# Attention stage: score units placed in pairs, value products issued for two steps at once, three transposed buffers

**Profile.** How to read it: one execution, slowest core, us unless ns; L and a number is a source line. 1 busy time by engine, 2 the same in 40 slices (tenths; PEclk the granted TensorE clock), 3 DMA queues, 4 the chain that set the end, 5 groups by cost and what they waited for, 6 DMA issues and landing times. The chain is left out here.

```text
span 5095.0 us, 78325 instructions
## 1 busy us (share of the span) xinstructions
PE 4347.4 (85%) x26505; PEld 2718.1 (53%) x26505; DVE 3499.8 (69%) x6644; ACT 3443.3 (68%) x6887; POOL 1619.9 (32%) x1358
## 2 busy tenths in 40 slices
PE   6777888777677786767689999989999999989999
PEld 3344444434343343434366777767777777754444
DVE  1277779888797898989477777787777778625111
ACT  1588888888787798872488888858788885520100
POOL 1345566667557757777210000000000000000000
PEclk8888889888788898978799999999999999999999
DMA  5211111100010111101421111011010010044422
GB/s 143 70 44 45 38 39 40 37 35 28 33 42 33 37 45 38 36 32 48 157 72 58 44 51 40 28 54 41 25 42 25 28 40 26 10 126 132 117 93 103
DMA packets 201975, 276.98 MB, mean 54 GB/s; under 512 B 50496, under 2 KB 134176, under 8 KB 201056
## 3 DMA queue, kind: packets, MB, share of 16 engines
q1 hardware_dynamic: 198624, 271.81, 16.9%
q10 hardware_dynamic: 2960, 0.17, 0.0%
HBM read 156.73 MB, written 114.16 MB: 53 GB/s over the span
## 5 line engine op out<-in xcount | busy, mean ns | idle before, releaser
L596 PE MATMUL bank<-w,x 128*128 128x512 f32 (+1 forms) x2848 | 1258.6, 598 | 19.2 <-DVE w L941 12.8
L1043 DVE TENSOR_SCALAR_CACHE_REDUCE ties<-score,cand 128x512 int8<-128x512 f32 (+13 forms) x448 | 1110.6, 2479 | 122.1 <-POOL score L917 106.7
L596 PEld LDWEIGHTS bank<-w,x 128*128 128x128 f32 x2848 | 576.9, 206 | 608.6 <-issue 549.7
L807 ACT ACTIVATE act_junk<-score,a_cand,a_sign 128x384 int8<-128x384 f32 (+13 forms) x420 | 879.4, 2094 | 14.0
L614 PE MATMUL bank<-kiT,qi 128*128 128x512 f32 (+3 forms) x1136 | 396.5, 489 | 450.5 <-ACT relu L737 244.9
L1834 DVE CUSTOM_DVE_ANT_0 row<-bank,mask 128x512 f32<-128x512 f32 (+3 forms) x1024 | 622.6, 639 | 181.6 <-PE bank L1573 180.3
L1540 POOL TENSOR_TENSOR near_bias<-table,mask 128x2048 f32<-128x2048 f32 (+1 forms) x32 | 129.5, 4047 | 1767.8 <-DVE part L1834 1751.4
L1768 ACT ACTIVATE pT<-bank 128x512 f32<-128x512 f32 (+2 forms) x704 | 368.4, 523 | 428.5 <-PE bank L1589 426.6
L1670 ACT ACTIVATE row<-row,top 128x1024 f32<-128x1024 f32 (+7 forms) x640 | 632.9, 990 | 4.0 <-DVE top L1847 4.0
L1573 PE MATMUL bank<-kT,qb 64*128 64x256 f32 (+1 forms) x4352 | 609.6, 397 | 9.0 <-DVE part L1834 5.6
L1589 PE MATMUL bank<-ident,row 128*128 128x128 f32 x4224 | 594.6, 281 | 26.4 <-DVE pT L1945 19.6
(11 more groups left out here) (255 smaller groups left out, 4900.1 us busy)
## 6 DMA issues: line engine op xcount, KB each, us to landing
qk_t<-ring SPq DMA_DIRECT2D x66, 256.0 KB, 2.0
gates<-ring SPq DMA_DIRECT2D x66, 256.0 KB, 2.0
gate<-gates SPq DMA_DIRECT2D x33, 512.0 KB, 3.4
out<-x_in SPq DMA_DIRECT2D x33, 512.0 KB, 2.9
x<-in_x_prompt SPq DMA_DIRECT2D x32, 512.0 KB, 3.7
mixed<-mixT SPq DMA_DIRECT2D x64, 256.0 KB, 2.0
mix_in<-mixed SPq DMA_DIRECT2D x32, 512.0 KB, 4.3
x_in<-in_x_prompt SPq DMA_DIRECT2D x32, 512.0 KB, 3.8
```

The source lines that it names most:

```text
L596: ins = pe.matmul(p_bank[n % 2][:, 0:n1 - n0], held[:, c * P:(c + 1) * P], w[:, c, n0:n1], start=(c == 0), stop=(c == KC - 1))
L807: tick(act.activation(junk, row, ACT.Sign, bias=c, scale=back, accum_out=a_sum[:, :]))
L1043: n = tick(dve.tensor_scalar(ties[:, 0:width], row, c.bitcast(F32), 0.0, ALU.is_ge, ALU.add, accum_out=counts[:, i:i + 1]))
```

**Old kernel.**

| what | value |
|---|---|
| time, median of 3 runs | 5096.12 us (5094.94 to 5097.05) |
| the profiled execution, its own time | 5096.76 us |
| its span | 5095.0 us |
| TensorE busy (matmul) | 4347.4 us, 85% |
| VectorE, ScalarE busy | 3499.8 us (69%), 3443.3 us (68%) |
| matmuls in the span | 26505 |
| copies of the transposed rows: ScalarE L1768, VectorE L1945 | x704 of 523 ns, x704 of 604 ns |
| score units' use on VectorE, L1834 | x1024 of 639 ns |

**Reference program.**

```
# A: heads 0..7, window of 128 keys back plus own chunk, with sinks
w = exp(s - m) / (sum(exp(s - m)) + exp(sink - m));  o_a = w @ v
# B: heads 8..15, per query only the top 256 admissible keys of the indexer
s = q . k * HEAD_DIM**-0.5 + bias[rel_bucket(idx - t_pos)]
o_b = softmax(where(valid, s, -inf)) @ v
y = x + concat(o_a * silu(g_a), o_b * silu(g_b)) @ w_out
```

**Modification.** Units 0 and 1 of a job are placed with step 1 of the job that carries them, units 2 and 3 with step 3, and so on (or with its last step). TensorE keeps a list of steps whose rows are transposed; when two are in it, it issues the value products of both, right behind the transposes of the following step and ahead of the score units placed there. `pT` gets a third buffer for each bank, and the copies wait for the products three steps back.

```diff
-            PLACED[_from, min(_j, n_steps(_from) - 1)].append(("score", _n, _j))
+            PLACED[_from, min(_j | 1, n_steps(_from) - 1)].append(("score", _n, _j))
...
+HELD = 3
...
-        pT = [[sb(f"pT_{h}_{i}", [P, STEP]) for i in range(2)] for h in range(2)]
+        pT = [[sb(f"pT_{h}_{i}", [P, STEP]) for i in range(HELD)] for h in range(2)]
...
-                                        pT[h][at % 2][:, b * P:(b + 1) * P], start=first, stop=last)
+                                        pT[h][at % HELD][:, b * P:(b + 1) * P], start=first, stop=last)
...
-            last = None
+            turned = []
             for n in range(N_JOBS):
                 for g in range(n_steps(n)):
                     turn(n, g)
+                    if len(turned) == 2:
+                        for x in turned:
+                            apply(*x)
+                        turned = []
+                    turned.append((n, g))
                     for kind, m, j in PLACED[n, g]:
                         if kind == "score":
                             score(m, j)
                         else:
                             turn_gate(m, j)
-                    if last is not None:
-                        apply(*last)
-                    last = (n, g)
-            apply(*last)
+            for x in turned:
+                apply(*x)
             turn_gate(TILES - 1, 1)
...
-                    if at >= 2:
-                        act.wait_ge(s_pv, at - 1)
+                    if at >= HELD:
+                        act.wait_ge(s_pv, at - HELD + 1)
...
-                    if at >= 2:
-                        dve.wait_ge(s_pv, at - 1)
+                    if at >= HELD:
+                        dve.wait_ge(s_pv, at - HELD + 1)
```

More of the change, by code:

```diff
@@ L1764, in _ @@
                     act.wait_ge(s_t0, at + 1)
-                    if at >= 2:
-                        act.wait_ge(s_pv, at - 1)
+                    if at >= HELD:
+                        act.wait_ge(s_pv, at - HELD + 1)
                     cols = n_blocks(n, g) * P
-                    act.activation(pT[0][at % 2][:, 0:cols], t_bank[0][:, 0:cols], ACT.Copy).then_inc(s_c0, 1)
+                    act.activation(pT[0][at % HELD][:, 0:cols], t_bank[0][:, 0:cols], ACT.Copy).then_inc(s_c0, 1)
                     for x in PLAN[n, g]:
@@ L1941, in _ @@
                     dve.wait_ge(s_t1, at + 1)
-                    if at >= 2:
-                        dve.wait_ge(s_pv, at - 1)
+                    if at >= HELD:
+                        dve.wait_ge(s_pv, at - HELD + 1)
                     cols = n_blocks(n, g) * P
-                    dve.tensor_copy(pT[1][at % 2][:, 0:cols], t_bank[1][:, 0:cols]).then_inc(s_c1, 1)
+                    dve.tensor_copy(pT[1][at % HELD][:, 0:cols], t_bank[1][:, 0:cols]).then_inc(s_c1, 1)
                     for kind, m, j in PLACED[n, g]:
```

**Forecast.** The prediction took TensorE as the limit in the attention stage (busy 248.55 of 250 us). Saved switches of -68 us and waits of +92 us summed to +24 us, giving 5118 us, range 5068 to 5165.

**Effect.** Change in run time: +1.8%.

| | median us | runs |
|---|---|---|
| before | 5095.53 | 5089.33 to 5097.05 (4 runs) |
| after | 5188.88 | 5187.05 to 5190.59 (4 runs) |

The ratio is 1.0185 (95% interval 1.017 to 1.0201): slower by 93 us. The direction was forecast; the size was not, and the time lies above the stated range (5068 to 5165).

What follows compares the result with a forecast made beforehand.

Steps and rivals of the forecast that it cites:

- That pairs meet, and where: Jobs 3 and 5 of tiles with three, five or seven steps begin on an odd step, so both pairs fall together.
- The step that failed first: Attention stage outside the meetings: waits only for score slots, 34 us and 10 us; none for copies where pairs alternate.
- 34 and 10: Score slots: 34 us at 32 places where a window score meets two units, 10 us at fourteen more places with three units.
- 1 us lost, 48 times, 48 us: Where pairs meet, the second transposes wait for VectorE's copy behind two units: about 1 us each, 48 us in all.
- The saved switches: Attention stage on TensorE: 0.10 us per switch of kind, 32 us from alternating jobs and 36 us elsewhere, together -68 us.
- The window score's term, 34 us: Steps where a window score meets two units: the third waits for one of two slots, 32 places at about 1 us.
- The rival: Attention stage: slack absorbs half the waits, all switches are saved, about 5074 us; faster by over 0.2% had chance 0.30.

**Why the prediction gave the right side and too small a loss.**

Words used here: a step transposes the rows of two heads and later multiplies them with the values (value products); a score unit is the piece of score work placed between the two; a job is the 1 to 8 steps of two heads of one query tile.

**The main cause.** The change is slower because its two pairings are counted differently: value products go by every second step of the stage, score units by every second step of their job. In jobs that begin on an odd step both pairs fall into one step and two sets of transposes follow each other, so the second waits for copies, VectorE's behind two units. With the score pairs shifted so that they alternate with the value pairs, and nothing else changed, the kernel took 5116.9 us in place of 5188.9: this is 72 of the 93 us. With the meeting kept and only VectorE's copy moved ahead of the second unit it took 5157.0 us, 32 us less. The 21 us that are left come with pairs that alternate: TensorE is busy 57 us less than before in the attention stage, but idles 78 us more.

**That pairs meet, and where: right.** The prediction named the jobs (3 and 5 of tiles with three, five or seven steps), the order and the waiting copy. In a quiet place its size was right too: a wait of 1 us less three saved switches of 0.10 us makes a net loss of 0.7 us, and two such steps took 6.99 us against 6.22, a loss of 0.77.

**The step that failed first: waits for copies were put at nothing wherever pairs alternate.** Outside the meetings the sum had only 44 us of waits, all for score slots (34 and 10). In the kernel with aligned pairs, which has almost no meetings, TensorE idled 78 us more than before: 47 us more of waits for the copies out of the transpose banks, and 23 us more for slots. The sum for that kernel would have been a gain of about 20 us (some 63 saved, 44 lost), and it was 22 us slower: this is some 40 of the 70 us by which the forecast was short.

**The step that failed second: "1 us lost, 48 times, 48 us" counted waiting alone.** As waiting it was about right: taking the meetings away took 49 us of idle time out of the stage. But it took 26 us of busy time out as well, for the same matmuls, so the meetings cost 75 us in the traces and 72 us by the medians. Most of the 26 us is, by estimate, the clock, for which the prediction had no term. TensorE worked 92.2 us of the stage at half clock in the change, 57.8 with aligned pairs and 39.9 before. If such work takes half as long at full clock, the clock is about 17 of the 72 us and 26 us between the change and the kernel before; both are estimates from these sums.

One place shows it, in job 5 of tile 26, where a window unit, a score pair and a value pair meet. TensorE waited 0.25 and 1.71 us within one set of transposes. Timeline of TensorE in the change:

```profile
4057.27 0.66 PE L1590 MATMUL bank<-ident,row 128*128 128x128 f32 x4 [0.25 <-ACT pT L1772]
4059.63 0.78 PE L1590 MATMUL bank<-ident,row 128*128 128x128 f32 x4 [1.71 <-DVE pT L1949]
4060.34 3.46 PE L1619 MATMUL bank<-pT,v 128*64 128x128 f32 x32
```

and the same stretch by windows (length, TensorE busy, granted clock, DMA share, GB/s):

```profile
4056.00:4058.00 2.00, 1.68 (x12) 1.00 0.00 0
4058.00:4059.60 1.60, 0.00 (x0) 1.00 0.04 10
...
4060.30:4061.00 0.70, 0.70 (x7) 0.50 0.00 0
...
4063.70:4065.00 1.30, 1.30 (x14) 1.00 0.00 0
```

After the empty stretch the granted clock is 0.50, the lower of its two levels (1.2 of 2.4 GHz), and the 32 value products take 3.46 us where they take 1.97 at full clock: 1.5 us more, nearly as much as the wait itself. The Trainium skill (TensorE: Matmul & The Clock Gate, Part 1) says that activity is what releases the lower level; the trace agrees, the clock is back at 1.00 after this block. Not every wait of this size does it: earlier in the same job, after a wait of 1.65 us, the granted clock stayed at 1.00.

That job went from 22.2 to 28.0 us (+5.8), while job 3 of the same tile went from 21.1 to 22.4 (+1.3); in job 5 VectorE also has the gate's scaling and the window unit. But the meetings are not dear in jobs 5 alone: of what the aligned pairs brought back, about 28 us lie in jobs 3 and 34 us in jobs 5.

**The saved switches: right in sign, not in the sum.** The prediction took 0.10 us for a switch between kinds of matmul, and -68 us in all; the change's busy time fell by 30.5 us in the stage, with the clock's estimated 26 us against it. Where the pairs alternate, two steps save two switches and 0.35 us (5.87 against 6.22), 0.17 us each, so one switch was priced too low there. TensorE's busy time in the attention stage fell by 57 us with aligned pairs. The Trainium skill (TensorEngine Tiling (Array Packing), Key Properties) says that a change of tiling mode drains TensorE; the three kinds here use 128x128, 64x128 and 128x64 of the array, and the trace agrees in so far as each switch less is 0.10 to 0.17 us less.

**The window score's term, 34 us: too high.** With the aligned pairs kept and the window unit moved out of the steps with a score pair, 15 us went away (5116.9 to 5101.6). A third unit's wait was 0.46 us in the place looked at, not the 1 us that was put for it. (32 places at 1 us make 32 us, not 34, and 5096 + 24 us is 5120, not 5118; neither slip matters here.)

**The rival, that the waits would be half absorbed and the kernel end at 5074 us: wrong.** TensorE's idle time in the stage rose by 127 us, where all of the predicted waits came to 92.

**What pairing does in general.** Before, transposes stood 3.11 us apart. With the value pairs alone they stand about 4 and 2.09 us apart, and that kernel took 5160.0 us, slower than before by 65 although the 48 meetings are gone in it. With the score pairs alone it took 5115.4, slower by 20. These two add up to 85 us, close to the 93 of the change, but costs that simply add are ruled out: both pairs alternating cost 22 us. Both pairs alternating bring back an even distance (2.95 and 2.92 us), and with the window unit moved as well the kernel took 5101.6 us, 1.0015 of before. So even the best form found gives nothing: the 58 us of busy time that this form saves in the stage (1932.5 to 1874.6) are met by 66 us more of idle time (78 to 144). Of these 66 us, some 46 are more waits for the copies out of the transpose banks (106.4 against 60.9) and 13 for a slot that a score unit on VectorE still holds (18.4 against 5.6). No run took them away; it stays open whether they could go.

**What to carry to other kernels.**

Grouping work of one kind saves switches on TensorE, but it also moves the points at which other engines get and give their buffers. Before pairing, write down the distance between the events that a single buffer ties together (here transposes and their copies), and check that every pairing is counted from the same start; two pairings counted from different starts will meet somewhere. Ask for waits also in the places where you count only savings: here, with the pairs aligned, they cost more than the savings brought (78 against 57 us). Price a new wait from a busy step as well as from a quiet one, and add the work that may run at half clock after it.

**What the runs showed that was not expected.**

- A wait of 1.71 us was followed by more than 2 us at half clock, which lengthened 32 matmuls from 1.97 to 3.46 us.
- Moving one copy earlier in VectorE's list, with TensorE's list unchanged, shortened TensorE's busy time by 23 us and its waits by only 14 us.
- The value pairs alone cost 65 us and the score pairs alone 20 us, yet both together and alternating cost 22 us: the two kinds of unevenness, about 4 and 2 us, cancel to 2.95 and 2.92 us in a quiet place.
